# Attention scores by pairs of heads on 128 partitions, with q and the attention's output in blocks of 64 tokens

## The diff under test

One score matmul now takes the two query heads `u` of one kv head as 128 stationary columns and writes 128 partitions, where it took one head and wrote 64. The two kv heads `h` write to two PSUM banks, with the chunks `e` side by side in a bank; before, the chunks `e` had a bank each and the heads `u` lay side by side. Partitions of a score tile now go by `u` and token, where they went by `h` and token. For this, q and the attention's output are kept in blocks of 64 tokens, the blocks of two heads alternating; whoever reads or writes them by head takes runs of 64 elements. The bias table is laid out on the host to match, and slices of the padded buffer on GpSimd go by stride 2.

```diff
@@ -220,7 +220,8 @@
         self.xnb = [cut(104552 + 2048 * i, [D], BF16) for i in range(2)]
         self.sqb = cut(108648, [D], BF16)
 
-        self.qT = cut(0, [8, NQ], BF16)
+
+        self.qT = cut(0, [4, 2 * NQ // 64, 64], BF16)
         self.attT = self.qT
         self.kT = cut(18432, [2, TC], BF16)
         self.kTc = cut(23552, [2, 2, 128], BF16)
@@ -302,6 +303,10 @@
         n = self.w_index[(s, name)] + 3
         if n < len(self.w_names):
             self.load(*self.w_names[n])
+
+    def chunk_blocks(self, x, i, n0, n1):
+
+        return x[:, i // 2].rearrange("p (k u) q -> p k u q", u=2)[:, n0 // 64:n1 // 64, i % 2, :]
 
 
     def attention_steps(self):
@@ -522,32 +527,35 @@
         pieces = self.pieces_between(s)
 
         def scores(n):
+
             t, j, b = steps[n]
+            masked = s == 0 and t == 1
+            banks = [self.claim(h, ("s", s, n, h), self.sig("dve_attn")) for h in range(2)]
+            if n == 0:
+
+                for ps in banks:
+                    for e in range(2):
+                        nc.tensor.matmul(ps[:, BAND * (e + 1) - 1:BAND * (e + 1)], lhsT=self.identb[:, :], rhs=self.halo_mask[:, 128:129],
+                                         start=True, stop=True)
             for e in range(2):
-                ps = self.claim(e, ("s", s, n, e), self.sig("dve_attn"))
                 q0 = 128 * (t - 1) + 64 * e
-                if n == 0:
-
-                    for u in range(2):
-                        nc.tensor.matmul(ps[:, BAND * (u + 1) - 1:BAND * (u + 1)], lhsT=self.identb[:, :], rhs=self.halo_mask[:, 128:129],
-                                         start=True, stop=True)
-                for u in range(2):
-                    i = 4 * j + 2 * b + u
-                    c0 = BAND * u
-                    masked = s == 0 and t == 1
-                    if masked:
+                k = 2 * (2 * (t - 1) + e)
+                c0 = BAND * e
+                if masked:
+                    for ps in banks:
                         nc.tensor.matmul(ps[:, c0:c0 + 192], lhsT=self.identb[:, :], rhs=self.halo_mask[:, 64 * e:64 * e + 192],
                                          start=True, stop=False)
-                    for h in range(2):
-                        p = slice(64 * h, 64 * h + 64)
-                        lhs = self.qT[p, i, q0:q0 + 64]
-                        if t < 9:
-                            m = nc.tensor.matmul(ps[p, c0:c0 + 192], lhsT=lhs, rhs=self.kT[p, j, q0:q0 + 192], start=not masked, stop=True)
-                        else:
-                            nc.tensor.matmul(ps[p, c0:c0 + 128], lhsT=lhs, rhs=self.kTc[p, j, e, :], start=True, stop=True)
-                            m = nc.tensor.matmul(ps[p, c0 + 128:c0 + 192], lhsT=lhs, rhs=self.kT[p, j, 1152 + 64 * e:1216 + 64 * e],
-                                                 start=True, stop=True)
-                m.then_inc(done.sem, done.count(("s", s, n, e)))
+                for h, ps in enumerate(banks):
+                    p = slice(64 * h, 64 * h + 64)
+                    lhs = self.qT[p, 2 * j + b, k:k + 2, :].rearrange("p u q -> p (u q)")
+                    if t < 9:
+                        m = nc.tensor.matmul(ps[:, c0:c0 + 192], lhsT=lhs, rhs=self.kT[p, j, q0:q0 + 192], start=not masked, stop=True)
+                    else:
+                        nc.tensor.matmul(ps[:, c0:c0 + 128], lhsT=lhs, rhs=self.kTc[p, j, e, :], start=True, stop=True)
+                        m = nc.tensor.matmul(ps[:, c0 + 128:c0 + 192], lhsT=lhs, rhs=self.kT[p, j, 1152 + 64 * e:1216 + 64 * e],
+                                             start=True, stop=True)
+                    if e == 1:
+                        m.then_inc(done.sem, done.count(("s", s, n, h)))
 
         def transposes(n):
             pe.wait_ge(self.sig("pool_attn"), ("pn", s, n))
@@ -565,19 +573,18 @@
             if b == 0:
                 self.claim(3, ("o", s, t, j), self.sig("act_attn"))
             pts = self.PTs[n % 2]
-            out = self.banks[3].rearrange("p (e a q) -> p e a q", e=2, a=4)
+            out = self.banks[3].rearrange("p (e b x) -> p e b x", e=2, b=2)
             for half in range(2):
                 for h in range(2):
                     d = slice(64 * (2 * j + h), 64 * (2 * j + h) + 64)
                     p = slice(64 * h, 64 * h + 64)
-                    a = slice(2 * b, 2 * b + 2)
-                    rhs = pts[:, half, :, p].rearrange("p (e u) q -> p e u q", e=2)
+                    rhs = pts[:, half, 2 * h:2 * h + 2, :]
                     if half == 1 or t < 9:
-                        m = nc.tensor.matmul(out[p, :, a, :], lhsT=self.Vt[:, t if t == 9 else t - 1 + half, d], rhs=rhs,
+                        m = nc.tensor.matmul(out[p, :, b, :], lhsT=self.Vt[:, t if t == 9 else t - 1 + half, d], rhs=rhs,
                                              start=(half == 0 and b == 0), stop=(half == 1), tile_position=(0, 64 * h), skip_group_check=True)
                     else:
                         for e in range(2):
-                            m = nc.tensor.matmul(out[p, e, a, :], lhsT=self.Vc[:, e, d], rhs=rhs[:, e], start=(e == 0 and b == 0), stop=False,
+                            m = nc.tensor.matmul(out[p, e, b, :], lhsT=self.Vc[:, e, d], rhs=rhs[:, e], start=(e == 0 and b == 0), stop=False,
                                                  tile_position=(0, 64 * h), skip_group_check=True)
             m.then_inc(done.sem, done.count(("o", s, n)))
 
@@ -680,16 +687,16 @@
         done = self.sig("pe_gate")
         if which == "b":
             pe.wait_ge(self.sig("act_mix"), ("ln", s, 7, 2))
-        src = self.attT if which == "a" else self.uT
         group = f"g{which}{c // 2}"
         v = self.weight(s, group)
         n0, n1 = NB[bi]
-        for part, c0, x, by in (("gate", (c % 2) * 128, self.hT[:, :, 128 + n0:128 + n1], "act_gate"),
-                                ("out", 256 + (c % 2) * 128, src[:, :, n0:n1], "dve_gate")):
+        hidden = lambda kc: self.hT[:, kc, 128 + n0:128 + n1]
+        branch = lambda kc: self.chunk_blocks(self.attT, kc, n0, n1) if which == "a" else self.uT[:, kc, n0:n1]
+        for part, c0, x, by in (("gate", (c % 2) * 128, hidden, "act_gate"), ("out", 256 + (c % 2) * 128, branch, "dve_gate")):
             key = (part, which, s, c, bi)
             ps = self.claim(self.ring(0, 8), key, self.sig(by))
             for kc in range(8):
-                m = nc.tensor.matmul(ps[:, 0:384], lhsT=v[:, kc, c0:c0 + 128], rhs=x[:, kc, :], start=(kc == 0), stop=(kc == 7))
+                m = nc.tensor.matmul(ps[:, 0:384], lhsT=v[:, kc, c0:c0 + 128], rhs=x(kc), start=(kc == 0), stop=(kc == 7))
             m.then_inc(done.sem, done.count(key))
         if c % 2 == 1 and bi == 2:
             self.slot_used(s, group, done, key)
@@ -861,7 +868,8 @@
             elif kind == "q" and other(i + bi) == "act":
                 n0, n1 = NB_Q[bi]
                 act.wait_ge(mm, key)
-                self.act_copy(self.qT[:, i, n0 - 128:n1 - 128], self.bank(key)[:, 0:n1 - n0], done, key, -0.125)
+                self.act_copy(self.chunk_blocks(self.qT, i, n0 - 128, n1 - 128), self.bank(key)[:, 0:n1 - n0].rearrange("p (k q) -> p k q", q=64),
+                              done, key, -0.125)
             elif kind == "k" and other(i + bi) == "act":
                 n0, n1 = NB_K[bi]
                 act.wait_ge(mm, key)
@@ -886,10 +894,9 @@
         pieces = self.pieces_between(s)
 
         def exponent(n):
-            for e in range(2):
-                act.wait_ge(self.sig("dve_attn"), ("s", s, n, e))
-                for u in range(2):
-                    k = 2 * e + u
+            for h in range(2):
+                act.wait_ge(self.sig("dve_attn"), ("s", s, n, h))
+                for k in range(2 * h, 2 * h + 2):
                     x = self.scb[n % 3][:, k, :]
                     i = nc.scalar.activation(out=x, in_=x, func=AF.Exp, scale=-1.0, bias=self.smst[:, n % 3, k:k + 1],
                                              accum_out=self.smst[:, n % 3, 4 + k:5 + k])
@@ -899,8 +906,8 @@
             t, j, b = steps[n]
             if b == 1:
                 act.wait_ge(self.sig("pe_attn"), ("o", s, n))
-                out = self.attT[:, 4 * j:4 * j + 4, 128 * (t - 1):128 * t].rearrange("p a (e q) -> p a e q", e=2)
-                self.act_copy(out, self.bank(("o", s, t, j)).rearrange("p (e a q) -> p a e q", e=2, a=4), done, ("o", s, t, j))
+                out = self.attT[:, 2 * j:2 * j + 2, 4 * (t - 1):4 * t, :].rearrange("p b (e u) q -> p b e (u q)", e=2)
+                self.act_copy(out, self.bank(("o", s, t, j)).rearrange("p (e b x) -> p b e x", e=2, b=2), done, ("o", s, t, j))
 
         self.act_turn = 0
         for n in range(ns + 3):
@@ -1252,15 +1260,15 @@
             t, j, b = steps[n]
             if n >= 3:
                 dve.wait_ge(self.sig("pool_attn"), ("pn", s, n - 3))
-            for e in range(2):
```

(34 more changed lines are left out.)

## What the kernel has to compute

```python
def _grouped_attention(qb, kb, vb, rel, valid, rel_table, sink):
    s = jnp.einsum('bnqkgd,bnjkd->bnkgqj', qb, kb,
                   preferred_element_type=jnp.float32) * (HEAD_DIM ** -0.5)
    bias = rel_table[_rel_bucket(rel)]
    bias = jnp.transpose(bias, (2, 0, 1)).reshape(KV_HEADS, GROUP, rel.shape[0], rel.shape[1])
    s = s + bias.astype(jnp.float32)
    s = jnp.where(valid[None, :, None, None, None, :], s, NEG)
    sk = sink.astype(jnp.float32).reshape(KV_HEADS, GROUP)[None, None, :, :, None, None]
    m = jnp.maximum(jnp.max(s, axis=-1, keepdims=True), sk)
    p = jnp.exp(s - m)
    p = p / (jnp.sum(p, axis=-1, keepdims=True) + jnp.exp(sk - m))
    o = jnp.einsum('bnkgqj,bnjkd->bnqkgd', p.astype(vb.dtype), vb)
    b, n, q = o.shape[:3]
    return o.reshape(b, n * q, Q_W)
...
    y_a = att @ w_attn_out
...
    x = x + gt1 * ((g_a * y_a + g_b * y_b) @ w_out)
```

## Baseline

| what | value |
|---|---|
| median of 3 runs | 1449.79 us (1375.69 to 1598.78) |
| the profiled execution: its time | 1375.19 us |
| the profiled execution: its span on the slowest core | 1373.7 us |
| spans of the eight cores | 1362.9 to 1373.7 us |
| PE busy | 1299.5 us (95%) |
| DVE / ACT / POOL busy | 591.3 / 532.9 / 322.0 us (43% / 39% / 23%) |
| share of PE in the chain that ended last | 85% |
| DMA in that chain | 5% |

### Profiler output for the unedited kernel

The page is one execution under the profiler, slowest core; times in us unless marked ns, Lnnn a source line. Parts: engine busy times, 40 slices in busy tenths (PEclk is TensorE's granted clock), DMA queues, the critical chain, the costliest instruction groups (busy, mean ns, idle before and its releaser), DMA issues.

```text
span 1373.7 us, 28181 instructions; the slowest of 8 cores (1362.9 to 1373.7 us)
## 1 busy us (share of the span) xinstructions
PE 1299.5 (95%) x10000; PEld 739.2 (54%) x10000; DVE 591.3 (43%) x1610; ACT 532.9 (39%) x1430; POOL 322.0 (23%) x435
## 2 busy tenths in 40 slices
PE   1799999999999999999999999999999989999997
PEld 1465555555664565565445655555655456666443
DVE  0355666476226422223473466655822632222125
ACT  1545667454115511113262376654621541111012
POOL 1103444210335200001221244432023510000121
PEclk9999999999999999999999999999999999999999
DMA  9916554578651433764527354547333153344223
GB/s 169 226 37 135 108 101 90 100 200 155 115 102 32 80 74 62 154 143 107 134 108 153 76 119 94 107 98 220 63 62 63 32 111 74 62 75 95 51 55 126
DMA packets 36262, 143.11 MB, mean 104 GB/s; under 512 B 7385, under 2 KB 9433, under 8 KB 26389
## 3 DMA queue, kind: packets, MB, share of 16 engines
q0 software_dynamic: 12432, 83.65, 34.3%
q1 hardware_dynamic: 23693, 57.67, 14.7%
HBM read 193.56 MB, written 11.40 MB: 149 GB/s over the span
## 4 chain that ended last, share of the span: by engine, by line
PE 85%; DMA 5%; ACT 3%; DVE 3%; issue 2%; POOL 1%; SPq 1%; POOLq 0%; DVEq 0%; ACTq 0%
PE psum_all L747 24%; PE psum_all L692 17%; PE psum_all L765 11%; PE psum_all L610 10%; PE psum_all L477 5%; DMA wsl<-wg 5%; PE psum_all L629 5%; PE psum_all L559 3%; PE psum_all L716 2%; PE psum_all L545 2%; PE psum_all L576 2%; DVE hT L1153 1%; ACT arena L805 1%; POOL arena L1650 1%; PE psum_all L484 1%
## 5 line engine op out<-in xcount | busy, mean ns | idle before, releaser
L747 PE MATMUL psum_all<-hT,wsl 128*128 128x384 bf16 x2112 | 345.3, 326 | 7.3 <-DMA wsl<-wg 3.2
L747 PEld LDWEIGHTS psum_all<-hT,wsl 128*128 128x128 bf16 x2112 | 205.8, 98 | 145.2 <-issue 10.3
L1478 DVE TENSOR_TENSOR arena<-psum_all,arena 128x384 bf16<-128x384 f32 x132 | 73.4, 557 | 261.9 <-PE psum_all L747 250.8
L765 PE MATMUL psum_all<-wsl,arena 128*128 128x512 bf16 x792 | 172.9, 379 | 0.0
L1035 ACT ACTIVATE arena<-psum_all 128x384 bf16<-128x384 f32 x132 | 64.8, 492 | 263.8 <-PE psum_all L747 260.7
L1598 POOL TENSOR_TENSOR arena<-arena 128x384 bf16<-128x384 f32 (+2 forms) x152 | 125.4, 846 | 150.4 <-DVE arena L1267 150.4
L894 ACT ACTIVATE arena<-arena 128x193 f32<-128x193 f32 x288 | 127.7, 445 | 80.6 <-DVE arena L1260 80.4
L298 POOL DMA_DIRECT2D wsl<-wg x68 | 37.5, 551 | 500.6 <-PE psum_all L747 241.8
L610 PE MATMUL psum_all<-hT,wsl 128*128 128x416 bf16 (+2 forms) x768 | 146.1, 336 | 0.0
L692 PE MATMUL psum_all<-hT,wsl 128*128 128x384 bf16 x768 | 141.3, 327 | 3.9 <-DMA wsl<-wg 1.7
L692 PE MATMUL psum_all<-arena,wsl 128*128 128x384 bf16 x768 | 141.4, 327 | 0.0
(11 more groups left out here) (119 smaller groups left out, 1364.1 us busy)
## 6 DMA issues: line engine op xcount, KB each, us to landing
wsl<-wg POOLq DMA_DIRECT2D x68, 1024.0 KB, 10.3
arena<-xp SPq DMA_DIRECT2D x34, 512.0 KB, 11.0
wsl<-wd POOLq DMA_DIRECT2D x8, 1408.0 KB, 9.9
yp<-arena SPq DMA_DIRECT2D x16, 512.0 KB, 2.7
arena<-arena SPq DMA_DIRECT2D x64, 78.2 KB, 2.4
arena<-arena SPq DMA_DIRECT2D x64, 78.2 KB, 2.2
arena<-arena SPq DMA_DIRECT2D x64, 78.1 KB, 2.8
arena<-arena SPq DMA_DIRECT2D x64, 78.1 KB, 2.2
```

Of the source, the lines that this page charges most:

```text
L747: m = nc.tensor.matmul(ps[:, 0:384], lhsT=v[:, kc, c0:c0 + 128], rhs=self.hT[:, kc, n0:n1], start=(kc == 0), stop=(kc == 7))
L765: m = nc.tensor.matmul(bank[t][:, :], lhsT=self.actT[:, 11 * kh + kc, 128 * t:128 * t + 128], rhs=v[:, kc, :], start=(kh == 0 and kc == 0) ...
L1478: i = nc.vector.tensor_tensor(out=self.actT[:, 2 * gi + fc, n0:n1], in0=self.bank(key)[:, 0:384], in1=self.sgs[turn % 2], op=ALU.mult)
```

## Expected

The prediction took TensorE to bound the attention stage; 8 to 15 us from the steps' scores and about 4 from tile 9 made 12 to 19 us off 1375, some perhaps lost to weight waits: 1361 us, range 1354 to 1372.

## On the chip

About level: a run takes 0.4% less time than it did.

The changed kernel takes 1369.43 us in the median of 6 runs (1368.65 to 1371.79). Its ratio to the kernel before is 0.996, with a 95% interval of 0.9949 to 0.9972: some 5.5 us faster (4 to 7), where 14.7 were forecast (1361 beside 1375.7). The quickest runs of before had 1375.7 us; its median is far above that because some of its executions ran with one die at a lower clock, and these are left out of the ratio. The profiled execution took 1369.22 us, against 1375.19.

A forecast was written before the change was run, and what follows sets the result against it.

The forecast's parts named there:

- The sum of TensorE's savings: Attention stage: halved score matmuls, tile 9 included, take 12 to 19 us off 1375.
- A step's scores: Attention step: from 0.46 us to 0.34 if matmuls run in line, 0.23 if kv heads overlap; 8 to 15 us over 64 steps.
- Tile 9: Its 128 score matmuls become 64; at 7.8 us before, it gives about 4 us.
- The masks: Masked start of the attention stage: keeps its count, so no saving was counted.
- 57 ns each, so the pairs overlapped in part: Score matmuls before: eight take 0.46 us, 57 ns each, against about 85 ns in line, so pairs partly overlapped.
- Runs of 64 elements: Attention half of the 768 gated matmuls (184 ns each by 141.4 us) and copies of q: taken as free.
- The strongest way to end slower: Runs of 64 slow 384 gated reads by a fifth, 40 ns each or 15 us, scores in line: about 1378 us.
- What TensorE sheds there should come off the end nearly in full, and a little later signal to VectorE should cost nothing: Attention stage: TensorE, busy 49.89 of 50 us, is the limit, so its 12 to 19 us saving nearly all reaches the end.

The follow-up runs named there:

- in turn: Changed kernel with eight one-head score matmuls a step, cycling the four quadrants: ratio 0.9949 with two banks; with one shared bank, quickest run 1370.58 us.
- in pairs: Changed kernel with one-head score matmuls, four on one diagonal quadrant pair, then four on the other: ratio 0.9953 with two banks, 0.9944 with one shared.

## Review

### Why the prediction was right in kind and wrong in size

The main cause of the measured outcome: the change frees 15.1 us of TensorE's time in the two attention stages, by running the scores on the whole 128 x 128 array instead of on half of it, and 6.1 us of that come back as new waits for VectorE and ScalarE, which already took nearly as long for a step as TensorE. Another 1.2 us goes to the other matmuls, 7.9 us are left in the stages, and 5.5 us at the end. With ScalarE's exponents shortened the same change was worth 11.8 us in the stages, where it is 7.9 with full ones.

**The sum of TensorE's savings was right: 12 to 19 us were forecast, 15.1 came.** The parts were not all right. A step's scores went from 0.46 to 0.27 us, within the 0.23 to 0.34 forecast, but these came from a wrong reading (next paragraph), so that is in part luck. Tile 9, whose scores are made in two pieces, was put at 4 us and gave 1.5: the forecast added the busy times of its two lines, 4.1 + 3.7 = 7.8 us, but their matmuls overlap, and together they held TensorE for 4.3 us. The masks, put at nothing, gave 0.8 us.

**The reading "57 ns each, so the pairs overlapped in part" was wrong.** 57 ns was 0.46 us by eight. The starts show that the matmuls ran two at a time (3 ns apart), in four rounds 83 to 106 ns apart, with an edge of 175 ns from the last start to the next group, where 83 would be a round. The number of rounds counts. With the merge undone, so that eight one-head matmuls filled all four quadrants, a step took 0.29 us and the kernel 0.9949 of the time before, as good as the change itself. With the pairs put back into one PSUM bank and the quadrants back into the old order it still had 0.9944. Neither the count of matmuls nor the bank nor the order gave the gain. The Trainium skill, "TensorEngine Tiling (Array Packing)", section Overview, lists 64x64 as four independent tiles; by the starts the trace agrees, two rounds of four. The edge comes with a change of the shape. In the kernel before, core 7, eight transposes (128x128) and a group of the same shape behind them:

```profile
164.01 0.62 PE L559 MATMUL psum_all<-identb,arena 128*128 128x128 bf16 x8
164.47 1.89 PE L610 MATMUL psum_all<-hT,wsl 128*128 128x512 bf16 x8
```

Here 0.46 us pass from first start to first start; where score matmuls (64x64) follow the transposes it is 161.38 - 160.84 = 0.54 us. From the last transpose's start it is 56 ns to a group of the same shape and 149 ns to another: a change of shape costs 93 ns. Behind the scores it is about as much (175 ns against a round of 83), and both edges stand in either kernel. The Trainium skill, "TensorEngine Tiling (Array Packing)", section Key Properties, says that changing the tiling mode drains the engine; the 93 ns agree with it.

**Runs of 64 elements cost nothing, as forecast.** The gated matmuls that read the attention's output in such runs took 141.5 us against 141.4, and a copy of q 555 ns against 553. The strongest way to end slower, by 15 us there, didn't happen.

**The step that failed: "What TensorE sheds there should come off the end nearly in full, and a little later signal to VectorE should cost nothing."** It was argued from shares of a stretch of 50 us: TensorE busy for 49.89, VectorE and ScalarE for about 34. Half of what TensorE shed in the attention stages, 7.9 of 15.1 us, came off them. VectorE and ScalarE take turns. In the first attention stage of the changed kernel, on core 3, VectorE, then ScalarE, then VectorE again (start, length):

```profile
113.84 0.35 DVE L1268 CUSTOM_DVE_ANT_0 arena<-psum_all,nbias 128x193 f32<-128x193 f32 x1
...
116.53 0.18 DVE L1275 RECIPROCAL arena<-arena 128x4 f32<-128x4 f32 x1 [1.51 <-ACT arena L901]
117.08 0.69 DVE L1326 SCALAR_TENSOR_TENSOR arena<-arena,psum_all 128x512 bf16<-128x512 f32 x1 [0.37 <-ACT arena L924]
117.69 0.35 DVE L1268 CUSTOM_DVE_ANT_0 arena<-psum_all,nbias 128x193 f32<-128x193 f32 x1
```

```profile
114.56 0.46 ACT L901 ACTIVATE arena<-arena 128x193 f32<-128x193 f32 x1 [2.32 <-DVE arena L1268]
...
115.90 0.44 ACT L901 ACTIVATE arena<-arena 128x193 f32<-128x193 f32 x1
116.25 0.19 ACT L901 ACTIVATION_READ_ACCUMULATOR arena<-arena 128x1 f32 x1
116.34 0.57 ACT L924 ACTIVATE arena<-psum_all 128x512 f32<-128x512 f32 x1
```

VectorE takes four minima, then stands for 1.51 us until ScalarE has its four exponents, takes the reciprocal, stands again for ScalarE's tanh, multiplies, and only then begins the next minima: 117.69 - 113.84 = 3.85 us a turn, with VectorE idle for 1.88 us of it. The kernel before has the same turn with the same 3.85 us. Over the stage the turns last 2.9 to 4.7 us (the first, with the start of the stage in it, 5.9), 3.8 on average. TensorE's step was 151.5 / 39 = 3.9 us before (36 steps and three to run out); without its waits it would now be (147.9 - 4.1) / 39 = 3.7 us, less than a turn. Wherever a step of TensorE is short, it now reaches the score banks before VectorE has emptied them. With the exponents cut from 445 to 337 ns, the changed kernel's stages lost another 4.8 us and the kernel reached 0.9924, while the kernel before, with the same cut, stayed at 0.9998: the turn limits the one and hardly the other. And where the clock was half for 3.4 us in the first attention stage, the stage took 153.2 to 154.0 us before the change, against 151.5 to 152.3 on cores without such a piece; after the change it took 147.9 us on all eight cores, with such a piece or without. A rival, that the later signal or the early claim of both banks causes the waits, was tested with the banks filled one after the other: the time stayed the same (0.9961).

The forecast of 1361 us was thus the sum without this price; with the 6.1 us of new waits and the 1.2 us in other matmuls added it would have been 1368, near the 1369.4 measured. 1369.4 is inside the range of 1354 to 1372, in its upper part, but the range was drawn without these waits, so that it holds the result is luck.

### What to carry to other kernels

An engine at two thirds of a stretch can still limit it, if it takes turns with another one within the stretch: before a saving on the busiest engine is counted in full, follow one turn of the others from start to the same start, and compare it with a step. For small matmuls, read the starts and count rounds instead of dividing a group's time by its count, and don't add the busy times of two lines whose matmuls alternate; a score of 64 x 64 blocks wants all four quadrants of the array in use, and then one matmul of 128 columns or two of 64 make no difference. A PSUM bank taken from a neighbour to relieve one wait may cost more than it brings: with three banks for the scores and three instead of four for the work between them, the ratio went from 0.996 to 1.0078.

### What was not expected of the hardware

- Four 64x64 matmuls on the four quadrants start within 10 ns (0, 4, 7, 10), and a second four 107 ns after the first.
- TensorE didn't keep to the program's order between quadrants. With both chunks of one diagonal pair written first, the starts were 0, 3, 13, 17 and then 107, 110, 120, 123 ns, four at once again. In the version of this in which a pair shares a bank, the signals hang on the program's fourth and eighth score matmul; in all 480 steps without a mask or tile 9 they are on the sixth and the eighth to start. With the two chunks of one kv head written first, wide matmuls started at 0, 6, 93, 99 ns, also in rounds of two; there the signals, on the second and fourth of the program, are on the third and fourth to start in 401 steps of the eight cores; only in 71, in most of which the second bank was waited for, are they on the second and fourth.
- Two matmuls that start 3 ns apart may write one PSUM bank, on different partitions, at no cost: the scores of a step took 0.29 us in turn and 0.30 in pairs with one bank as with two.
- A change of the shape of TensorE's matmuls costs 93 ns: behind 128x128 transposes the next group starts after 56 ns if it has the same shape, and after 149 ns if it is 64x64 or 128x32 (151 to 152 for 64x128).
